# Starting four of the eight sliding-cache copies in the mixing steps

### What does this kernel compute?

```python
# short_conv_layer, then one sparse-attention layer on the same x
u = rms_norm(x, g) @ w_in                        # 2048 -> 8192
y = silu(z) * (b_gate * conv3(c_gate * h))
x = x + y @ w_out                                # "mixing steps" hold this product
kv = (rms_norm(x, g_kv) @ w_kv)                  # 2048 -> 3072: key and value steps
k = rope(rms_norm(kv[:, :, :, 0], g_k), pos)
q = rope(rms_norm((rms_norm(x, g) @ w_qz)[..., :HD], g_q), pos)   # query steps
...
# sample: the sliding cache, old rows and then the 8 new ones; its last 512 rows are an output
kvw = jnp.concatenate([state_win.astype(win.dtype), win], axis=1)
...
win_state = kvw[:, kvw.shape[1] - min(WINDOW, kvw.shape[1]):]
```

### What does the change do?

The copies 0 to 3 are issued inside the mixing loop, after the weight loads n = 3 and n = 7 of each of its two turns. The key and value loop keeps one copy at the end of each of its three turns (4, 5, 6), and the query loop one at the end of its second turn (7). The query loop becomes a Python loop, written out twice, in place of one that branches on the chip.

```diff
+            def window_copy(b):
+
+                sp.dma_start(win_s[bass.ds(b, 1), 0:WIN - T].rearrange("o l c g d -> o (l c g d)"),
+                             state_win[bass.ds(b, 1), T:WIN].rearrange("o l c g d -> o (l c g d)")).then_inc(wcopy, 16)
+
             for i in range(2):
                 for n in range(8):
                     wload(sp, w_out_a[0], n % 2, i * (4 * UNIT) + n // 2 * UNIT, i * 8 + U_MIX + n, n)
                     if i == 0 and n % 2 == 0:
                         page_loads(B - 1, n // 2)
-
-            def window_copy(b):
-
-                sp.dma_start(win_s[bass.ds(b, 1), 0:WIN - T].rearrange("o l c g d -> o (l c g d)"),
-                             state_win[bass.ds(b, 1), T:WIN].rearrange("o l c g d -> o (l c g d)")).then_inc(wcopy, 16)
+                    if n % 4 == 3:
+                        window_copy(i * 2 + n // 4)
 
             sp.dma_start(wgt, w_qz[0, :, 4 * HDALL:4 * HDALL + GATES].rearrange("(k p) c -> p k c", p=P)).then_inc(wg_in, 16)
             with sp.Fori(0, 3) as i:
                 for n in range(8):
                     wload(sp, w_kv, n % 2, i * (8 * HD) + n // 2 * UNIT, i * 8 + U_KV + n, n)
-                    if n % 4 == 3:
-                        window_copy(i * 2 + n // 4)
-            with sp.Fori(0, 2) as i:
+                    if n == 7:
+                        window_copy(i + 4)
+            for i in range(2):
                 for n in range(8):
                     wload(sp, w_qz[0], n % 2, i * (4 * UNIT) + n // 2 * UNIT, i * 8 + U_QUERY + n, n)
-                window_copy(i + 6)
+                if i == 1:
+                    window_copy(7)
```

### What did one profiled run look like?

One profiled execution on the slowest core, in us unless ns is written; L12 is line 12 of the kernel. 1 busy time (PEld: TensorE's weight loads), 2 busy tenths in 40 slices (PEclk: granted clock), 3 DMA queues, 4 the chain that ended last, 5 costly groups with the idle time before them and its releaser, 6 DMA issues.

```text
span 1776.6 us, 41544 instructions
## 1 busy us (share of the span) xinstructions
PE 1725.7 (97%) x14518; PEld 1616.5 (91%) x14518; DVE 903.3 (51%) x1142; ACT 677.1 (38%) x1302; POOL 1157.9 (65%) x990
## 2 busy tenths in 40 slices
PE   8899999999999998999999999999999999998898
PEld 7899999999999997999999888888888888988898
DVE  5852422421432116463888856666757666575600
ACT  6433333333334344444544343333334332334333
POOL 4576666666666674877777666576666657665575
PEclk9999999999999999999999999999999999999899
DMA  7578887778788555665575487867768786775453
GB/s 213 165 248 264 258 266 251 261 261 269 245 264 263 180 162 191 199 219 186 176 242 144 155 252 224 256 214 242 223 196 251 217 260 205 250 219 174 151 177 101
DMA packets 275442, 386.11 MB, mean 217 GB/s; under 512 B 18775, under 2 KB 210668, under 8 KB 274796
## 3 DMA queue, kind: packets, MB, share of 16 engines
q1 hardware_dynamic: 268842, 372.97, 66.8%
q10 hardware_dynamic: 6500, 11.95, 2.0%
HBM read 375.46 MB, written 25.90 MB: 226 GB/s over the span
## 4 chain that ended last, share of the span: by engine, by line
PE 48%; POOL 23%; issue 21%; DVE 6%; POOLq 1%; ACT 1%; DMA 0%; ACTq 0%; DVEq 0%; SPq 0%
PE ps L673 42%; POOL w_lo L607 23%; PE ps L677 6%; DVE big L1430 1%; DVE big L1202 1%; DVE big L1370 1%; POOLq L606 1%; DVE big L1428 0%; DVE hn_lo L1196 0%; DVE big L1376 0%; DVE big L1381 0%; DVE big L1375 0%; DVE big L1374 0%; ACT wring L1918 0%; DMA big<-in_w_qz 0%
## 5 line engine op out<-in xcount | busy, mean ns | idle before, releaser
L607 POOL TENSOR_TENSOR w_lo<-wring,w_hi 128x512 fp32r<-128x512 f32 x672 | 921.6, 1377 | 390.4 <-ACT w_hi L1681 325.4
L673 PE MATMUL ps<-hn_hi,w_hi 128*128 128x320 f32 (+1 forms) x2960 | 946.9, 320 | 25.4 <-POOL w_lo L607 10.2
L673 PE MATMUL ps<-hn_hi,w_lo 128*128 128x320 f32 (+1 forms) x2960 | 918.6, 310 | 0.0
L673 PE MATMUL ps<-hn_lo,w_hi 128*128 128x320 f32 (+1 forms) x2960 | 918.5, 310 | 0.0
L673 PEld LDWEIGHTS ps<-hn_hi,w_hi 128*128 128x128 f32 (+1 forms) x2960 | 559.0, 189 | 52.7 <-issue 29.2
L673 PEld LDWEIGHTS ps<-hn_lo,w_hi 128*128 128x128 f32 (+1 forms) x2960 | 559.6, 189 | 1.9 <-issue 0.2
L673 PEld LDWEIGHTS ps<-hn_hi,w_lo 128*128 128x128 f32 (+1 forms) x2960 | 558.7, 189 | 0.4
L1681 ACT CAST w_hi<-wring 128x512 fp32r<-128x512 f32 x480 | 296.0, 619 | 521.8 <-PE ps L673 508.9
L613 POOL TENSOR_SCALAR w_hi<-wring 128x512 fp32r<-128x512 f32 x128 | 88.6, 692 | 129.0 <-PE ps L673 75.7
L318 ACT COPY big<-ps 128x512 f32<-128x512 f32 x160 | 86.8, 590 | 171.3 <-PE ps L677 170.0
L673 PE MATMUL ps<-big 128*32 128x512 f32 (+7 forms) x1216 | 136.2, 373 | 2.0 <-POOL big L634 0.9
(11 more groups left out here) (168 smaller groups left out, 1321.7 us busy)
## 6 DMA issues: line engine op xcount, KB each, us to landing
wring<-in_w_in_a SPq DMA_DIRECT2D x128, 512.0 KB, 4.1
big<-in_cache_kv SPq DMA_DIRECT2D x128, 512.0 KB, 5.8
wring<-in_cache_kv SPq DMA_DIRECT2D x192, 256.0 KB, 4.0
wring<-in_w_qz SPq DMA_DIRECT2D x128, 256.0 KB, 4.0
wring<-in_w_kv SPq DMA_DIRECT2D x48, 512.0 KB, 3.8
wring<-in_w_out_a SPq DMA_DIRECT2D x32, 512.0 KB, 3.7
wring<-in_w_qz SPq DMA_DIRECT2D x32, 512.0 KB, 4.2
wring<-in_state_win SPq DMA_DIRECT2D x64, 256.0 KB, 3.9
```

The costliest lines, as they stand in the source:

```text
L607: nc.gpsimd.tensor_tensor(w_lo[:, h], raw, as_f32(w_hi[:, h]), ALU.subtract).then_inc(split_out, 1)
L673: return nc.tensor.matmul(out, lhsT, rhs, start=start, stop=stop, **kw)
```

### How fast was the old version?

| | before |
|---|---|
| median of 3 runs | 1778.73 us (1777.08 to 1780.83) |
| the profiled execution, its own time | 1778.4 us |
| its span | 1776.6 us |
| busy share: PE, VectorE, ScalarE, GpSimd | 97%, 51%, 38%, 65% |
| mean granted TensorE clock | 0.99 |
| DMA | 386.11 MB, mean 217 GB/s |
| copies of the sliding cache | 8, of 2016 KB, median 10.3 us from issue to landing |
| the copies are issued at | 688, 723, 753, 783, 814, 844, 913 and 978 us |
| weight loads of the mixing steps issued | 525 to 645 us |
| pages issued during the mixing steps | at 530, 546, 562 and 579 us |
| weight loads of the key and value steps issued | 649 to 844 us |
| weight loads of the query steps issued | 848 to 978 us |

### What was predicted before the run?

The prediction took TensorE to bound the kernel nearly everywhere (97% busy). Its terms, -4.5 - 1.0 + 0.5 = -5.0 us, took 1778.7 to about 1773.7 us, with a range of 1769 to 1780 us.

### Faster or slower?

Run time stayed within half a per cent, down by 0.25%.

The kernel after the change takes 1772.72 us (median of 18 executions, 1768.23 to 1778.17), the kernel before beside it 1777.1 us (18 executions, 1773.04 to 1783.39). The ratio is 0.9975 with a 95% interval of 0.9966 to 0.9984: about 4.4 us faster. Single executions of one kernel lie some 10 us apart, so only medians and intervals tell a difference of this size. The two profiled executions differ by 6.1 us, a little more than the medians do; what stages and holes cost is read from them, one execution of each kernel.

The account below looks back on a forecast made before the run.

Parts of the forecast that it names:

- The query hole: Query steps, copy issued at 913 us: taking it away was counted to regain 4.5 us of 6.5 us.
- The rest of the hole: Query steps: the row stores remain after the change, so only 4.5 of the 6.5 us were counted as regained.
- the deduction for the stores: Query steps: because the row stores remain, the gain was counted as 4.5 us instead of 6.5 us.
- The copy and the stores do harm together: Query steps: the 913 us copy shares DMA engines with row stores; ScalarE waits 2.7 us, then TensorE 4.0 us.
- 1.0 us in the key and value steps: Copy at 688 us meets the residual stream's store; ScalarE waits 4.2 us, TensorE loses 1.0 us, counted as gained.
- 0.5 us lost in the mixing steps: First new copy, at about 555 us, meets page loads at DMA share 0.86 and delays weights: 0.5 us lost.
- The other three copies: Mixing steps: three of the four new copies fall where DMA is only about 0.45 busy, so they cost nothing.
- its two other terms: 1.0 us gained in the key and value steps and 0.5 us lost in the mixing steps.

### Why the prediction came true, and where its reasons did not hold

The forecast was 5.0 us less, from 1778.7 to 1773.7 us. Measured were 1772.72 us beside 1777.1 us, 4.4 us less (2.8 to 6.0 by the interval).

The main cause: in the query steps the copy issued at 913 us ran together with ScalarE's stores of the new rows. A weight load landed 2.7 us late for ScalarE, which so came late to its squares; TensorE stood still for 4.00 us, and in the 5 us from the end of that hole its granted clock was 0.50, the lower of its two levels (1.2 GHz and not 2.4), with 15 matmuls. After the change the hole is 2.32 us and the clock behind it 1.00, with 31 matmuls. With that copy alone moved to the mixing steps the kernel took 0.9974 of its time before (0.9958 to 0.9989), as large a gain as the whole change's within the intervals; with only the three copies of the key and value steps moved, 0.9997 (0.9983 to 1.0010).

- **The query hole, 4.5 us regained of the 6.5 us that hole and slow clock cost.** Right in size: the query steps became 4.07 us shorter in the trace. 1.68 us of that are the shorter hole; the other 2.4 us are matmuls that no longer run at the lower clock (15 in 5 us before, 31 after).
- **The rest of the hole, said to be kept open by the row stores.** Wrong. With the row stores moved away as well, the hole stayed at 2.33 us (2.32 us with them) and the time at 0.9976. In the traces VectorE's chain of the head norm ends last there: its 4.16 us reciprocal and 0.94 us scaling just ahead of ScalarE's copy out of PSUM. ScalarE waits 0.3 us for it, so about 2.0 us would remain without that chain, an estimate from these two numbers; no run changed VectorE's work. That the deduction for the stores had about the right size was luck.
- **The copy and the stores do harm together.** Right. With the stores moved and the copy left, the copy landed in 10.3 us and not 13.9 us, and the weight wait was gone; with the copy moved and the stores left it was gone too. The Trainium skill, "DMA: Bandwidth & Descriptors", section "Issuing engines are not separate DMA queues", says that DMAs of different issuing engines end up on the same 16 DMA engines and interleave; the trace agrees, with these 10.3 and 13.9 us for a copy of SyncE's queue without and with stores of ScalarE's. How much of the hole the stores added by their issue on ScalarE, 0.77 and 0.90 us right ahead of its end, no run separates.
- **1.0 us in the key and value steps.** Not settled. The trace has 1.23 us less, but these steps took 197.8 to 200.3 us in five traces with the copy left at 688 us; the three copies moved by themselves gave 0.5 us less with an interval on both sides of zero.
- **0.5 us lost in the mixing steps.** Nothing was lost: 123.38 us before and after, although the first copy drove the DMA share from 0.86 to 1.00 for 20 us. No engine waited for a weight load there, so the slots ahead took up the whole delay. The other three copies were free, as forecast, but the DMA share of 0.45 was read from one stretch for all three; at 585 to 605 us and at 645 to 665 us, where two of them went, it was about 0.6 before.
- **The step that was missing: the written-out query loop.** The prediction gave it no term. Written out alone, with every copy at its place in the queue, the kernel took 0.9977 (0.9964 to 0.9990), as large a gain as the change's within the intervals, though its one trace has only 2.0 us less in the query steps. The copy went out 0.8 us earlier against the row stores, landed in 12.0 us, and the weight wait fell to 1.0 us. With the branching loop kept and the query copies issued two loads earlier the hole closed to its floor too (2.33 us, ratio 0.9987, 0.9976 to 0.9998). So the change works on the hole in two ways at once, and the gains do not add, since the floor of 2.3 us stands under both.

The forecast of the time came out because the copy it named was enough by itself, and because its two other terms, which the runs do not bear out, come to only 0.5 us together.

### What carries over to other kernels?

In these runs a transfer that nothing waits for was free only where the loads behind it had slack. Look for the copy after which an engine waits on a load and TensorE then has a hole; move that one, or issue it a little earlier, and leave the harmless ones. Ask also what is the next-latest thing at the hole, for that is the floor, and repairs that end at the same floor do not add. A rewritten loop in the same diff is a change of its own: price it by a run of its own.

### What did the runs show that was not expected?

- With the query loop written out, the issue of a 2016 KB copy came 0.8 us earlier, ahead of one 512 KB store instead of behind it. With that went 1.9 us less to its landing (13.9 to 12.0 us) and 1.7 us less wait for the load behind it (2.7 to 1.0 us).
- Where that copy was issued between 910 and 914 us beside the row stores, the issue of a 128 KB row store on ScalarE just ahead of the hole's end took 0.99 to 1.82 us, in three traces; with the copy elsewhere and the stores in place, 0.63 us, in three traces.
- The granted clock behind the hole did not follow its length alone. Behind holes of 2.3 us it was 1.00 in four traces and 0.66 in one, the run with the row stores moved and the copies left. Here the 5 us from the end of the hole in the kernel before (4.00 us), in that run (2.32 us) and in the kernel after (2.32 us):

```profile
933.58:938.58 5.00, 5.00 (x15) 4.20 (x16) 4.74 (x6) 0.01 (x1) 2.28 (x2) 0.50 0.71 211
...
929.78:934.78 5.00, 5.00 (x20) 4.68 (x21) 4.77 (x7) 0.00 (x0) 1.51 (x1) 0.66 0.61 171
...
931.36:936.36 5.00, 5.00 (x31) 4.68 (x32) 4.77 (x7) 0.00 (x0) 1.51 (x1) 1.00 0.83 252
```

TensorE is busy for all 5.00 us in each, with 15, 20 and 31 matmuls. All four traces with a copy issued at 910 to 914 us have the lower clock there, and the four others do not; whether that copy has a part in it, or a single execution decides it by chance, no run here shows. So a trace of one execution gives the hole well (2.30 to 2.33 us in five kernels), and what the clock takes behind it with less certainty.
